# Gate products of the per-layer injection: all eight units from split operands, the weights' low parts made by GpSimd

## The diff under test

All eight units use split operands. The first unit of each half of the columns does its three products as three passes over the eight feature steps: high-high, low part of `X` with high weights, high part of `X` with low weights; the other units go on taking the three products step by step. The low parts of the weights are made by GpSimd in place of VectorE, 16 subtractions of 128x512 in each layer. The units run in the order (0,0), (1,0), (0,1), (2,0), (1,1), ... in place of (0,0), (0,1), (1,0), (2,0), (1,1), .... ScalarE rounds five of the eight weight steps before it copies tile 0 out, and VectorE computes the low part of tile 0 inside tile 1's norm and that of tile 1 ahead of tile 2's norm.

```diff
-        UNITS = [(0, 0), (0, 1), (1, 0), (2, 0), (1, 1), (2, 1), (3, 0), (3, 1)]
-        SPLIT_FROM = 2
+        UNITS = [(0, 0), (1, 0), (0, 1), (2, 0), (1, 1), (2, 1), (3, 0), (3, 1)]
...
-                    if u < SPLIT_FROM:
-                        pe.wait_ge(self.s_wg[c], 16)
+                    first_of_half = [unit[1] for unit in UNITS].index(c) == u
+                    out = PS[:, self.gate_bank(u), :]
+                    pe.wait_ge(turn.copied, 2 * t + 2)
+                    if first_of_half:
+                        for k in range(KD):
+                            pe.wait_ge(self.s_gh, KD * c + k + 1)
+                            pe.matmul(out, XH2[:, k, ts], WGH[c][:, k, :], start=(k == 0), stop=False)
+                    pe.wait_ge(self.s_xl, 2 * t + 2)
+                    if first_of_half:
+                        for k in range(KD):
+                            pe.matmul(out, XL2[t, k // 4][:, k % 4, :], WGH[c][:, k, :], start=False, stop=False)
+                        for k in range(KD):
+                            pe.wait_ge(self.s_gl, KD * c + k + 1)
+                            m = pe.matmul(out, XH2[:, k, ts], WGL[c][:, k, :], start=False, stop=(k == KD - 1))
                     else:
...
                 norm.act_tile(act, 0)
-                turn.act(act, 0)
+                gate_weights_high(0, 0, 5)
+                turned_high(0)
                 norm.act_tile(act, 1)
-                gate_weights_high(0)
+                gate_weights_high(0, 5)
+                turned_high(1)
+                gate_weights_high(1, 0, 4)
                 norm.act_tile(act, 2)
-                turned_high(1)
-                gate_weights_high(1)
+                gate_weights_high(1, 4)
                 gate(0)
...
+            def pool(self, pool):
+
+                for c in range(2):
+                    for k in range(KD):
+                        pool.wait_ge(self.s_gh, KD * c + k + 1)
+                        pool.tensor_tensor(WGL[c][:, k, :], WG[c][:, k, :], WGH[c][:, k, :].bitcast(F32), ALU.subtract)\
+                            .then_inc(self.s_gl, 1)
...
-                def normalise(t):
+                def normalise(t, ahead_of_norm=lambda: None):
...
                     for c in range(2):
                         norm.dve_stats(dve, own, t, c)
+                    ahead_of_norm()
                     norm.dve_tile(dve, own, t, self.s_part if t == 0 else None)
...
                 normalise(0)
-                normalise(1)
+                normalise(1, lambda: turned_low(0))
+                turned_low(1)
                 normalise(2)
-                turned_low(1)
-                gate_weights_low(0)
                 turned_low(2)
-                gate_weights_low(1)
                 normalise(3)
```

More of the change, by code:

```diff
@@ L1249, in build @@
         XH2 = three(again("x_turned_high", "XT", 0, 4096)[:, :], SEQ)
-        XL2 = {(1, 0): three(again("x_turned_low10", "w1", 0, 512)[:, :], P),
+        XL2 = {(0, 0): three(again("x_turned_low00", "w1", 512, 512)[:, :], P),
+               (0, 1): three(again("x_turned_low01", "w1", 1024, 512)[:, :], P),
+               (1, 0): three(again("x_turned_low10", "w1", 0, 512)[:, :], P),
                (1, 1): three(again("x_turned_low11", "w1", 2816, 512)[:, :], P),
@@ L1408, in gates @@
                     ts = slice(t * P, (t + 1) * P)
-                    first_of_half = [unit[1] for unit in UNITS].index(c, SPLIT_FROM) == u
-                    if u < SPLIT_FROM:
-                        pe.wait_ge(self.s_wg[c], 16)
-                    else:
[L1413 to L1422, removed]
+                    first_of_half = [unit[1] for unit in UNITS].index(c) == u
@@ L1423, in gates @@
                             pairs = [(XH2[:, k, ts], WGH[c][:, k, :]), (XH2[:, k, ts], WGL[c][:, k, :]),
                                      (XL2[t, k // 4][:, k % 4, :], WGH[c][:, k, :])]
-                        for r, (lhsT, rhs) in enumerate(pairs):
-                            m = pe.matmul(PS[:, self.gate_bank(u), :], lhsT, rhs, start=(k == 0 and r == 0),
-                                          stop=(k == KD - 1 and r == len(pairs) - 1))
+                            for r, (lhsT, rhs) in enumerate(pairs):
+                                m = pe.matmul(out, lhsT, rhs, start=(k == 0 and r == 0), stop=(k == KD - 1 and r == 2))
@@ L1469, in turn_back @@
                         if t == 1:
-                            pe.wait_ge(self.s_xl, 2 * (T - 1))
+                            pe.wait_ge(self.s_xl, 2 * T)
                         if t >= 2:
@@ L1479, in turn_in @@
                         turn.wait(pe, t - 1)
-                    if t >= 2:
-                        pe.wait_ge(self.s_xl, 2 * (t - 1))
+                        pe.wait_ge(self.s_xl, 2 * t)
                     for u in range(2):
@@ L1523, in gate, with gate_weights_high @@
                     act.activation(sig[u % 4], PS[:, self.gate_bank(u), :], ACT.Sigmoid).then_inc(self.s_sig, 1)
-                def gate_weights_high(c):
+                def gate_weights_high(c, first=0, end=KD):
                     act.wait_ge(self.s_wg[c], 16)
-                    for k in range(KD):
+                    for k in range(first, end):
                         act.activation(WGH[c][:, k, :], WG[c][:, k, :], ACT.Copy).then_inc(self.s_gh, 1)
@@ L1578, in act @@
                         act.activation(high, raw, ACT.Copy).then_inc(self.s_ih, 1)
+            def pool(self, pool):
+                for c in range(2):
+                    for k in range(KD):
+                        pool.wait_ge(self.s_gh, KD * c + k + 1)
+                        pool.tensor_tensor(WGL[c][:, k, :], WG[c][:, k, :], WGH[c][:, k, :].bitcast(F32), ALU.subtract)\
+                            .then_inc(self.s_gl, 1)
+                pool.wait_ge(self.s_gl, 2 * KD)
             def dve(self, dve, own):
@@ L1793, in _ @@
                     further.pool(pool, more, fill_table)
+                    inj.pool(pool)
                 @block.tensor
```

## What the kernel has to compute

```python
for i in range(DEPTH):
    ...
    m = hierarchical_moe(x, ...)
    x = layer_norm(ALPHA * x + m, ln2_g[i], ln2_b[i])
    x = x + jax.nn.sigmoid(x @ ple_w_gate[i]) * (p[i] @ ple_w_proj[i])
```

## Baseline

| | |
|---|---|
| median of 3 runs | 1542.55 us (1542.47 to 1542.98) |
| the profiled execution's own time | 1543.0 us |
| its span in the profile | 1541.1 us |
| TensorE busy | 1445.9 us (94%) |
| VectorE busy | 498.2 us (32%) |
| ScalarE busy | 374.1 us (24%) |
| GpSimd busy | 214.2 us (14%) |
| mean granted TensorE clock | 0.982 |
| gate products of both layers, fp32 part (L1426) | 64 records of 592 ns |
| gate products of both layers, split part (L1426) | 288 records of 389 to 397 ns |

### One profiled run, no edit

The page is one execution under the profiler, slowest core; times in us unless marked ns, Lnnn a source line. Parts: engine busy times, 40 slices in busy tenths (PEclk is TensorE's granted clock), DMA queues, the critical chain, the costliest instruction groups (busy, mean ns, idle before and its releaser), DMA issues. The chain is left out here.

```text
span 1541.1 us, 18993 instructions
## 1 busy us (share of the span) xinstructions
PE 1445.9 (94%) x6928; PEld 751.5 (49%) x6928; DVE 498.2 (32%) x1256; ACT 374.1 (24%) x754; POOL 214.2 (14%) x314
## 2 busy tenths in 40 slices
PE   8999989999999999989999999989999999999997
PEld 7887863333333333326768667833333333333345
DVE  4445551101001111129669563710100101111085
ACT  4124011111111111114546782211111111111141
POOL 0004011111111111110003461011110110111100
PEclk9999969999999999999999999899999999999999
DMA  8130779999999999994501005699999999999951
GB/s 305 55 137 7 300 304 405 395 430 428 431 428 430 428 430 429 427 410 159 202 19 55 1 2 210 248 387 427 429 429 430 429 428 429 428 429 428 417 212 54
DMA packets 77130, 478.95 MB, mean 311 GB/s; under 512 B 16797, under 2 KB 18849, under 8 KB 44297
## 3 DMA queue, kind: packets, MB, share of 16 engines
q1 hardware_dynamic: 68632, 463.85, 72.7%
q0 software_dynamic: 8000, 13.11, 2.3%
q10 hardware_dynamic: 432, 1.11, 0.2%
HBM read 467.57 MB, written 23.59 MB: 319 GB/s over the span
## 5 line engine op out<-in xcount | busy, mean ns | idle before, releaser
L1095 PE MATMUL PS<-wide,w 128*64 128x512 f32 x1984 | 448.9, 605 | 37.6 <-ACT w L1114 29.0
L1095 PEld LDWEIGHTS PS<-wide,w 128*64 128x64 f32 x1984 | 139.5, 139 | 315.3 <-issue 275.8
L1109 PE MATMUL PS<-slim,w 128*64 128x512 f32 x992 | 224.3, 593 | 11.8 <-issue 10.2
L1121 DVE TENSOR_TENSOR w<-w,PS 128x256 f32<-128x256 f32 x64 | 27.0, 422 | 501.6 <-ACT w L1118 501.6
L1109 PEld LDWEIGHTS PS<-slim,w 128*64 128x64 f32 x992 | 73.4, 137 | 152.2 <-issue 149.9
L1118 ACT ACTIVATE w<-PS 128x256 f32<-128x256 f32 x64 | 24.5, 383 | 490.6 <-PE PS L1095 490.6
L1124 DVE COPY w<-PS 128x256 f32<-128x256 f32 x64 | 27.2, 425 | 293.1 <-PE PS L1102 293.1
L1766 POOL COPY w<-w 128x1 uint32 (+1 forms) x62 | 17.0, 274 | 700.6 <-ACT w L1910 700.6
L1074 PE MATMUL PS<-X,picks 128*64 128x512 f32 x448 | 100.9, 592 | 0.0
L1910 ACT ACTIVATE w<-PS,w 128x512 f32<-128x512 f32 x62 | 42.6, 687 | 206.6 <-PE PS L1109 206.6
L1047 POOL DMA_INDIRECT y_rows<-w x62 | 62.6, 1010 | 53.3 <-POOL w L1766 53.3
(11 more groups left out here) (328 smaller groups left out, 2060.9 us busy)
## 6 DMA issues: line engine op xcount, KB each, us to landing
wide<-in_moe_w_gu SPq DMA_DIRECT2D x124, 2048.0 KB, 21.3
slim<-in_moe_w_down SPq DMA_DIRECT2D x62, 2048.0 KB, 21.7
w<-in_moe_w_gu SPq DMA_DIRECT2D x4, 2048.0 KB, 12.1
wide<-in_ple_w_gate SPq DMA_DIRECT2D x4, 2048.0 KB, 14.3
w<-in_ab_w_in SPq DMA_DIRECT2D x2, 2048.0 KB, 12.9
w_in<-in_ab_w_in SPq DMA_DIRECT2D x2, 2048.0 KB, 9.4
out_raw<-in_ab_w_out SPq DMA_DIRECT2D x2, 2048.0 KB, 11.3
XT<-in_moe_w_down SPq DMA_DIRECT2D x2, 2048.0 KB, 10.1
```

The source lines that it names most:

```text
L1095: m = pe.matmul(PS[u * SLOTS:(u + 1) * SLOTS, 2 + q, :], xeT[q][:, k, :], gu[k].rearrange("p (a u c) -> p a u c", a=2, u=2)[:, :, u, :], s ...
L1109: m = pe.matmul(PS[u * SLOTS:(u + 1) * SLOTS, 6 + q, :], gT[:, k, :], dn[k][:, u * NB:(u + 1) * NB], start=(k == 0), stop=(k == FF // P - 1))
```

## Timing with the edit

Change in run time: +1.3%.

The changed kernel takes 1562.72 us (median of 4 executions, 1560.42 to 1564.92) against 1542.51 us before: a ratio of 1.0133, 95% interval 1.0117 to 1.0149. The profiled execution of the changed kernel took 1560.42 us, the lowest of its four.

What follows compares the result with a forecast made beforehand. TensorE was taken to bound the stage; 3.1 us saved against about 5.4 us of later start, pacing and waits gave +2.3 us a layer, +4.5 us in all: 1546.8 us, between 1541.0 and 1551.5 us.

Steps and rivals of the forecast that it cites:

- TensorE's saving: Two units a layer go from plain, 7.10 us, to split, 5.55 us: 3.1 us a layer saved on TensorE.
- VectorE's 9.8 us of weight subtractions: Weight subtractions leaving VectorE: claimed worth nothing, since TensorE did not wait for them.
- the new order costs 2.3 us a layer: Start through third unit: about 5.4 us of later start, pacing and waits against 3.1 us saved, +2.3 us a layer.
- tile 2's norm stands behind tile 1's low part: VectorE starts tile 2's norm only after tile 1's low part, 707.2 to 715.2; TensorE waits 1.2 us.
- the end of unit (0,0): First unit, after GpSimd's low parts end about 703.9: ends near 704.6, where the plain one ended at 704.1.
- GpSimd at 8 x 1.27 = 10.2 us: GpSimd's eight low parts of the first half's weights: 10.2 us, from 693.6 to about 703.9.
- VectorE's norm of tile 2 at 8.0 us: VectorE's tile 2 norm keeps its 8.0 us and only moves, from 700.05 to 708.05 into 707.2 to 715.2.
- about 2.7 us of TensorE idleness: TensorE waits in each layer: about 1.5 us idle before unit (1,0), 1.2 us for tile 2's norm.

## Looking back

### Why the prediction had the side right and the size wrong

The prediction said slower by 4.5 us, 1546.8 us, from 1541.0 to 1551.5 us. It became slower by 20 us, out of its range.

**The main cause.** GpSimd's subtractions and VectorE's norm run at the same time and slow each other, and the new order has put both on the one path that TensorE waits for. With the subtractions cut to 8 of 512 columns each, and the order, the waits and the number of products kept, the kernel took 1547.28 us instead of 1562.72 us; with those of the first half of the weight columns alone cut it took 1556.96 us, with those of the second half alone 1550.97 us.

**Right: TensorE's saving is real but small.** Two units a layer, each 7.1 us in plain fp32 and 5.55 us in split form, save 3.1 us a layer; the changed kernel's split units show the same 5.55 us from sigmoid to sigmoid. **Right: VectorE's 9.8 us of weight subtractions were worth nothing**, since TensorE did not wait for them: moved from VectorE to GpSimd in the kernel before, they brought nothing (1544.65 us, 1.0008 of before). Both came from rows of the stage itself.

**Right: the new order costs 2.3 us a layer net of that saving.** The prediction walked tile 0's copy, unit (0,0), tile 1's turn and copies, tile 2's norm and the third unit, and got +2.3 us a layer. With the subtractions cut, that stretch took 26.25 us against 23.95 us before, +2.3 us, and the whole kernel +0.27% (interval 0.16 to 0.38), about 4 us. The dependence that does it is the one named: tile 2's norm stands behind tile 1's low part, which stands behind a turn that no longer hides behind a unit. In that run this norm ran from 706.97 to 715.03 and TensorE waited 1.09 us for it, where the prediction had 707.2 to 715.2 and 1.2 us. One step of the match is luck: the prediction let GpSimd's low parts set the end of unit (0,0), near 704.6, and with them out of the way TensorE got there at 704.50 because it waited 0.7 and 0.5 us for ScalarE's copy of tile 0 and roundings, which the prediction had not listed.

**Wrong: GpSimd at 8 x 1.27 = 10.2 us.** The 1.27 us came from subtractions elsewhere in the kernel. Here eight took 12.06 us, and they began at 694.43, not 693.6, as ScalarE's first rounding began at 693.71 and not at 693.0, so they were done at 706.49 instead of 703.9. TensorE waited for the last two, and turned tile 1 11.2 us (second layer) and 11.5 us (first) after tile 0 instead of 8.9 us: 2.3 to 2.6 us a layer.

**Wrong: VectorE's norm of tile 2 at 8.0 us.** That was its time with GpSimd idle. It took 10.9 us: three of its 1024-wide operations went from 1.2 or 1.3 us to between 2.1 and 2.3 us. With the second half's subtractions cut it was 8.08 us again. This is 2.8 us a layer.

**Missing: the clock, a consequence of the two.** The prediction listed about 2.7 us of TensorE idleness and left the clock at full. With the subtractions cut TensorE waited 4.0 us a layer in this stretch and the clock did stay at 1.00, so the prediction's full clock fitted its own, shorter waits. In the changed kernel the waits came to 6.7 us in the first layer and 8.2 us in the second, and the one of 2.49 us ahead of tile 2's turn (1.09 us with the subtractions cut) was followed in the second layer by a granted clock of 0.53, the 1.2 GHz level for most of 5 us. From tile 2's turn to the sigmoid of the third unit TensorE took 8.9 us there. The same work took 6.6 us at full clock, both in the first layer and with small products put into TensorE's waits: 2.3 us in the second layer. In the first layer the fall came earlier, onto tile 1's turn (1.91 instead of 1.04 us) and unit (1,0). Tile 2's norm began 3.2 us after the start of that turn instead of 2.5 us, 0.7 us on the path; the norm covered the rest. The sum of the waits does not tell by itself where the clock falls: with only the second half's subtractions cut TensorE waited 5.7 us in the first layer and the clock did not fall, and 4.5 us in the second, where it fell on unit (1,0).

The sum for the second layer: the new order 2.3, GpSimd 2.3, the norm 2.8 and the clock 2.3 make 9.7 us, where 9.5 us were measured; for the first 2.3 + 2.6 + 2.8 + 0.7 = 8.4 against 8.3. Where the other timed executions of the changed kernel lost 2 to 4.5 us more than the profiled one is open, as they have no trace; that the clock falls at another place is possible but was not shown for them. In a second trace of the changed kernel the stretch took 33.7 us in both layers, with the low clock on tile 2's turn and behind it in both (0.52 and 0.51).

**Why the same contention cost next to nothing elsewhere.** With GpSimd making the low parts in the kernel before, VectorE's operations stretched just as much (2.10 to 2.29 us), and the time was 1544.65 us, 1.0008 of before with an interval from 0.9993 to 1.0024. There tile 2 was done 4.2 us later, but TensorE was still busy with two 7 us units and turned it only 0.7 us later; the interval would hide as much in both layers. The stretch costs its full length only where the order leaves it no slack, and that order is the rest of the change.

### What to carry to other kernels

Before an elementwise job moves to GpSimd, list which VectorE operations will run beside it and how many tensors each reads from SBUF; price both engines by rows where they overlap, not by rows where one is alone. If no such row exists, take as the bad case that each wide operation with two inputs in SBUF is lengthened by most of one GpSimd operation, here 0.8 to 1.1 us, and see whether the path has that slack. Then add up TensorE's waits again with the stretched times, and give the range a term for the work behind them at the 1.2 GHz level. Here the clock stayed up with 4.0 us of waits a layer and fell with 6.7 and 8.2 us (of two layers in between, it fell in the one with 4.5 us and not in the one with 5.7 us), and a fall cost up to 2.4 us, as much as each of the other terms.

### What the runs showed of the hardware

Not all of VectorE's operations beside GpSimd's subtractions were slowed. These are groups by shape of the changed kernel (busy us, mean ns), first VectorE's:

```profile
L1603 DVE SCALAR_TENSOR_TENSOR X<-X,w 128x1024 f32<-128x1024 f32 x6 | 10.4, 1726 | 4.4 <-DMA slim<-y_rows 4.4
L1605 DVE TENSOR_TENSOR X<-X,slim 128x1024 f32<-128x1024 f32 x6 | 9.3, 1546 | 0.2
L1607 DVE TENSOR_TENSOR X<-X,PS 128x1024 f32<-128x1024 f32 x6 | 7.3, 1220 | 2.4 <-PE PS L1398 2.3
```

```profile
L1588 POOL TENSOR_TENSOR gate_low<-wide,gate_high 128x512 fp32r<-128x512 f32 x32 | 50.5, 1610 | 49.7 <-ACT gate_high L1529 49.7
```

The means are over slowed and free operations. Single ones, beside GpSimd's subtractions, are these:

```profile
710.27 6.99 POOL L1588 TENSOR_TENSOR gate_low<-wide,gate_high 128x512 fp32r<-128x512 f32 x4 [3.78 <-ACT gate_high L1529]
712.67 2.18 DVE L1605 TENSOR_TENSOR X<-X,slim 128x1024 f32<-128x1024 f32 x1
714.89 1.22 DVE L1607 TENSOR_TENSOR X<-X,PS 128x1024 f32<-128x1024 f32 x1
```

An addition of two SBUF tensors took 1.23 us in the kernel before, and at 712.67 in the changed one 2.18 us; the same addition with one input in PSUM kept 1.22 us at 714.89, while GpSimd was in its four-operation run at 710.27 to 717.26, and so did the statistics (one input). The low parts of `X` (one input in PSUM) kept 0.64 us each beside GpSimd's first eight. GpSimd's operation rose from 1.27 to 1.61 us in the mean. With the subtractions cut to 8 columns, one of them takes 0.20 us where VectorE's operations leave it free, and three take 2.22 us beside two wide additions:

```profile
706.81 0.20 POOL L1594 TENSOR_TENSOR gate_low<-wide,gate_high 128x8 fp32r<-128x8 f32 x1 [5.52 <-ACT gate_high L1534]
706.97 1.22 DVE L1609 SCALAR_TENSOR_TENSOR X<-X,w 128x1024 f32<-128x1024 f32 x1
707.33 2.22 POOL L1594 TENSOR_TENSOR gate_low<-wide,gate_high 128x8 fp32r<-128x8 f32 x3 [0.32 <-ACT gate_high L1534]
708.22 1.27 DVE L1611 TENSOR_TENSOR X<-X,slim 128x1024 f32<-128x1024 f32 x1
```

So the small one waits for the wide one: in these rows the two engines take turns. The Trainium skill's page "SBUF — State Buffer", section "SBUF: two separate sides", has this as a rule: GpSimd's port pair is VectorE's second one, and a VectorE operation with two SBUF inputs and a GpSimd operation that reads SBUF exclude each other for a whole instruction. The rows here agree with it: 2.18 us for the addition with two SBUF inputs, 1.22 us for the one with a single SBUF input.
